# A decoder layer's branch gates: sixteen tiles of plain fp32 between the steps of softmax attention, in place of three-product tiles in the output stage

## The chip, the cores and the metric

The kernel runs on one core of a Trainium2 chip. A core has TensorE (PE in the rows; PEld is its loading of weights, which overlaps matmuls), VectorE (DVE), ScalarE (ACT), GpSimd (POOL) and SyncE (SP, which here only issues DMAs). Matmuls write to PSUM, whose eight banks are `ps[0]` to `ps[7]`. The metric is the device time of one execution in microseconds; lower is better.

## The reference

One layer: a hybrid mixer, then a mixture of experts. Batch 1, 512 tokens, width 1024. What the change touches is how the mixer's two branches are gated and merged:

```python
c_q, c_kv, k_rope, slab, gate_a, gate_b = _split(h @ w_in, IN_SIZES)
o_a = mla_branch(c_q, c_kv, k_rope, ...)     # 8 heads of 96, causal softmax, then @ w_o_mla
o_b = rwkv7_branch(slab, ...)                # ... then @ w_o
merged = sigmoid(gate_a) * o_a + sigmoid(gate_b) * o_b
return merged @ w_out                        # x = x + gate1 * that; then the experts
```

`gate_a` and `gate_b` are two 512 by 1024 products of `h` (512 by 1024) with 1024 columns each of `w_in`. They need only `h`, which is there before both branches begin.

## The kernel before

The program is a row of stages; each is a block of code with one instruction stream per engine, and no engine enters a stage before all have left the one ahead of it. The order within a stream is the order in which the code is written. Engines wait for each other by semaphores that count steps: `te.wait_ge(*act.at("tq33"))` lets TensorE wait until ScalarE has done the step named `tq33`. A wait holds everything behind it on that engine.

The stages are: conditioning (0 to about 130 us), projections, the RWKV recurrence (to about 368 us), latent attention (`phase_mla`, 368 to 487 us), the output stage (`phase_output`, 487 to 684 us), routing, and from about 750 us the experts.

Large weights come in chunks of 2 MB into a ring of three slots (`g.ring`); SyncE loads a chunk when its slot is free. `hT` holds `h` transposed: 8 tiles `k` of 128 features by 512 tokens.

**Latent attention** has a preparation and the softmax part. The preparation runs over four blocks `t` of 128 tokens:

- `up(t)` on TensorE (L1002, L1007): q into banks 0 and 1, k and v into banks 2 and 3.
- ScalarE copies these into `qk` and `v_tok` (L1104 to L1111), squares them (L1115), and after VectorE's sum over each head (L1178) takes the root (L1117).
- VectorE scales by the reciprocal (L1182), GpSimd multiplies by the norm weights (L1072), VectorE turns by the rotary angles (L1189 to L1192, the last step being `o2_`).
- TensorE transposes the 16 heads in four groups `tq{t}{j}` into banks 4 to 7 (L1019), one bank per group, and ScalarE copies them out (`turned(t)`, L1095) into `qkT`.

TensorE's order is `up(0)`, then for each `t`: `up(t + 1)`, `tq` of `t`. ScalarE's order for each `t` is: copies, square, root of `t`, and then `turned(t - 1)`.

The softmax part runs over 32 units `u` (four query blocks by eight heads; the key length grows from 128 to 512). In each unit TensorE computes `scores(u + 2)` (L1027, with the causal mask added by L1028), `turn(u)`, the transposes of the probabilities (L1036), and `values(u - 1)` (L1045). VectorE finds the maximum, ScalarE takes exponentials (L1132) and copies the transposed probabilities (L1127). Scores use banks 0 to 2, `turn` 3 and 4, `values` 5 and 6; bank 7 is idle. At the end 16 transposes of the outputs (L1062) give `oT`.

**The output stage** computes, in fp32, the two branch products `oa`, `ob` (eight tiles of 128 features by 512 tokens each, over 4 tiles of the inner dimension), then the gate tiles `ga`, `gb` (eight each, over 8 `k`), and then `w`, the product of `merged` with `w_out` (16 tiles of 128 by 256 over 8 `k`). Gates and `w` are computed from pairs of fp32r parts: both operands are split into a high part (ScalarE, L1304, L1327, L1324) and a rest (VectorE, L1351, L1356, L1368), and three products replace one. All matmuls of the stage have line L1269. ScalarE takes the sigmoid of each gate tile (L1313), VectorE multiplies (L1364) and adds (L1383). The first tile of `w` waits for each `k` of `merged`'s rest in turn (`s0` to `s7`).

## Times and profile before

| | |
|---|---|
| median of 3 runs | 1952.78 us (1951.27 to 1953.49) |
| the profiled execution | 1948.68 us, its span 1946.9 us |
| TensorE busy | 1824.0 us, 94% of the span |
| VectorE / ScalarE / GpSimd busy | 73% / 56% / 17% |
| mean granted TensorE clock | 0.962 of full |
| latent attention / output stage | 368 to 487 us / 487 to 684 us |

Times in a view are counted from the span's start. A busy TensorE isn't TensorE at its peak, since the end of each matmul is modelled and overlaps the next one's start; the distance between two starts says what a matmul costs. An fp32 matmul of two operands leaves two records, an fp32 transpose and an fp32r matmul one. In the chain that ended last nothing but TensorE has a share of 1% or more.

### The profile page before, as it was taken

The page shows a single profiled execution, that of the slowest core. Times are in us where ns is not written, and L with a number is a line of the kernel's source. Part 1 is how long each engine was busy: PE and PEld are TensorE (multiplying, and loading weights), DVE is VectorE, ACT ScalarE, POOL GpSimd, SP SyncE. Part 2 cuts the span into 40 slices and gives each one's busy share as a digit, 9 for nine tenths or more (in the row PEclk, how much of TensorE's full clock was granted, in tenths as well). Part 3 has the DMA queues.
Part 4 walks back from the last instruction along what each step waited for, and adds up shares of the span by engine and source line. Part 5 has one row for each costly group of instructions (what it writes and reads, how often), then busy time and mean ns, then how long its engine had stood idle before and what let it go on. Part 6 is the DMA issues. An engine that isn't in the chain of part 4 may idle for free.

```text
span 1946.9 us, 30583 instructions
## 1 busy us (share of the span) xinstructions
PE 1824.0 (94%) x11056; PEld 1411.0 (72%) x11056; DVE 1420.9 (73%) x1609; ACT 1090.1 (56%) x1175; POOL 339.9 (17%) x248
## 2 busy tenths in 40 slices
PE   5899999669999956999999999999999999999998
PEld 2444599348477954888888888888888888888883
DVE  3516833555234447999999999999999999999994
ACT  2014222355213124777777777777777777777771
POOL 4000240120000001131221221222212212213120
PEclk9999999779999956999999999999999999999998
DMA  9920000300131217999999999999999999999995
GB/s 343 353 79 0 1 4 4 151 6 1 43 130 44 87 57 273 377 368 371 365 369 373 365 369 367 368 366 368 371 369 366 369 372 369 370 365 369 371 363 223
DMA packets 247409, 500.39 MB, mean 257 GB/s; under 512 B 14730, under 2 KB 16839, under 8 KB 246131
## 3 DMA queue, kind: packets, MB, share of 16 engines
q1 hardware_dynamic: 235108, 480.87, 68.2%
q0 software_dynamic: 9648, 17.32, 2.4%
q10 hardware_dynamic: 2592, 1.31, 0.3%
q8 instruction: 47, 0.77, 0.2%
q14 instruction: 14, 0.11, 0.0%
HBM read 495.76 MB, written 21.51 MB: 266 GB/s over the span
## 4 chain that ended last, share of the span: by engine, by line
PE 61%; DVE 0%; ACT 0%; ACTq 0%; issue 0%
PE bank L1798 18%; PE bank L1796 18%; PE bank L1797 18%; PE bank L1793 2%; PE bank L1811 1%; PE bank L1783 1%; PE bank L1874 1%; PE bank L1868 1%; DVE sb_e_lo L1994 0%; ACT sb_e_hi L1880 0%; DVE sb_mod L2082 0%; DVE sb_mod L2085 0%; DVE sb_x L2087 0%; ACTq L1729 0%; DVE sb_x_lo L1991 0%; ACT sb_y L1890 0%
## 5 line engine op out<-in xcount | busy, mean ns | idle before, releaser
L1994 DVE TENSOR_TENSOR sb_e_lo<-sb_w_raw,sb_e_hi 128x2048 fp32r<-128x2048 f32 x388 | 875.7, 2285 | 1.8 <-ACT sb_e_hi L1880 1.8
L1880 ACT CAST sb_e_hi<-sb_w_raw 128x2048 fp32r<-128x2048 f32 x389 | 742.7, 1910 | 81.3 <-PE bank L1798 48.0
L1796 PE MATMUL bank<-sb_e_hi,sb_x_hi 128*128 128x512 f32 x1032 | 409.7, 397 | 0.0
L1798 PE MATMUL bank<-sb_e_hi,sb_x_lo 128*128 128x512 f32 x1032 | 404.5, 392 | 0.0
L1797 PE MATMUL bank<-sb_e_lo,sb_x_hi 128*128 128x512 f32 x1032 | 403.5, 391 | 0.0
L1965 POOL TENSOR_TENSOR sb_tick<-sb_ones 128x1 f32<-128x1 f32 x64 | 180.2, 2816 | 870.7 <-DVE sb_row L2063 697.2
L1798 PEld LDWEIGHTS bank<-sb_e_hi,sb_x_lo 128*128 128x128 f32 x1032 | 194.1, 188 | 42.3
L1797 PEld LDWEIGHTS bank<-sb_e_lo,sb_x_hi 128*128 128x128 f32 x1032 | 194.5, 188 | 40.1
L1796 PEld LDWEIGHTS bank<-sb_e_hi,sb_x_hi 128*128 128x128 f32 x1032 | 194.7, 189 | 36.4
L1796 PE MATMUL bank<-sb_e_hi,sb_a_hi 128*128 128x512 f32 x512 | 205.8, 402 | 0.0
L1798 PE MATMUL bank<-sb_e_hi,sb_a_lo 128*128 128x512 f32 x512 | 200.5, 392 | 0.0
L1797 PE MATMUL bank<-sb_e_lo,sb_a_hi 128*128 128x512 f32 x512 | 199.9, 390 | 0.0
L1798 PEld LDWEIGHTS bank<-sb_e_hi,sb_a_lo 128*128 128x128 f32 x512 | 96.1, 188 | 20.9
L1797 PEld LDWEIGHTS bank<-sb_e_lo,sb_a_hi 128*128 128x128 f32 x512 | 96.5, 188 | 18.4
L1796 PEld LDWEIGHTS bank<-sb_e_hi,sb_a_hi 128*128 128x128 f32 x512 | 96.3, 188 | 18.0
L1925 ACT ACTIVATE sb_a_hi<-bank 128x256 fp32r<-128x256 f32 x128 | 49.2, 384 | 94.9 <-PE bank L1811 94.9
L454 PE MATMUL bank<-sb_hT,sb_ring 128*128 128x512 f32 x224 | 96.5, 593 | 1.5 <-PEq L147 1.5
L2036 DVE SCALAR_TENSOR_TENSOR sb_a_lo<-bank,sb_a_hi 128x256 fp32r<-128x256 f32 x128 | 54.0, 422 | 50.3 <-ACT sb_a_hi L1925 50.3
L454 PEld LDWEIGHTS bank<-sb_hT,sb_ring 128*128 128x128 f32 x224 | 42.6, 190 | 55.3 <-issue 55.3
L1887 ACT ACTIVATE sb_mod<-bank 128x256 f32<-128x256 f32 x129 | 49.3, 382 | 49.2 <-PE bank L1798 49.2
L2001 DVE TENSOR_SCALAR sb_mod<-bank 128x256 f32<-128x256 f32 x129 | 54.2, 420 | 29.2 <-ACT sb_mod L1887 29.2
L1883 ACT CAST sb_x_hi<-bank 128x512 fp32r<-128x512 f32 x66 | 38.8, 587 | 55.9 <-PE bank L1783 55.9
(398 smaller groups left out, 2496.7 us busy)
## 6 DMA issues: line engine op xcount, KB each, us to landing
sb_w_raw<-in_w_gate_up_dram SPq DMA_DIRECT2D x262, 1024.0 KB, 6.8
sb_w_raw<-in_w_down_dram SPq DMA_DIRECT2D x128, 1024.0 KB, 7.2
sb_ring<-in_ada_w_dram SPq DMA_DIRECT2D x12, 2048.0 KB, 11.7
sb_ring<-in_w_in_dram SPq DMA_DIRECT2D x7, 2048.0 KB, 9.9
sb_x<-in_x_dram SPq DMA_DIRECT2D x2, 2048.0 KB, 13.3
sb_ring<-in_w_out_dram SPq DMA_DIRECT2D x2, 2048.0 KB, 7.8
sb_e_hi<-y_rows SPq DMA_DIRECT2D x4, 1024.0 KB, 8.3
sb_e_lo<-y_rows SPq DMA_DIRECT2D x4, 1024.0 KB, 15.7
```

The costliest lines, as they stand in the source:

```text
L454: mm = te.matmul(bank[name][:, 0:cols], lhsT, rhs, start=(n == 0), stop=(n == len(pairs) - 1))
L1793: te.matmul(out, g.bias_pick[:, :], g.bias[:, 256 * what:256 * what + 512], start=True, stop=False)
L1796: te.matmul(out, hi[:, k0 + k, :], w_hi, start=(first and k == 0 and what >= 2 * GU), stop=False)
L1797: te.matmul(out, hi[:, k0 + k, :], w_lo, start=False, stop=False)
L1798: mm = te.matmul(out, lo[:, k0 + k, :], w_hi, start=False, stop=(last and k == 3))
L1880: return sc.copy(g.e_hi[:, p % PARTS, :, :], raw(p))
L1887: return sc.activation(gated_c[:, n % 2, :], gate, ACT.Silu, scale=ALPHA)
L1925: sc.activation(g.a_hi[:, 2 * n:2 * n + 2, :], ps[bank][:, 0:2 * P].rearrange("p (k n) -> p k n", k=2), ACT.Copy, scale=1.0 / ALPHA).then_ ...
L1965: po.tensor_tensor(g.tick[:, i:i + 1], g.ones[:, 0:1], g.ones[:, 0:1], ALU.mult).then_inc(ticked, 1)
L1994: return ve.tensor_tensor(g.e_lo[:, p % PARTS, :, :], raw(p), g.e_hi[:, p % PARTS, :, :].bitcast(F32), ALU.subtract).then_inc(split_done[p ...
L2001: return ve.tensor_scalar(up_c[:, n % 2, :], ups(n), LIMIT + 1.0, 1.0 - LIMIT, ALU.min, ALU.max)
L2036: ve.scalar_tensor_tensor(g.a_lo[:, at, :], ps[bank][:, 0:2 * P].rearrange("p (k n) -> p k n", k=2), 1.0 / ALPHA, g.a_hi[:, at, :].bitcast ...
```

## The change

The ring's order of chunks changes: the four chunks of gate weights come before those of `w_o_mla` and `w_o`. In latent attention TensorE computes the sixteen gate tiles as plain fp32 products, each of 8 matmuls with 512 columns, all in bank 7. Four tiles are computed in the preparation, one whole tile per `t` between `up(t + 1)` and `tq` of `t`; ScalarE copies each out after `turned(t - 1)`. The other twelve are spread over the 32 units, three matmuls in each, between `scores(u + 2)` and `turn(u)`; the even ones are copied out by ScalarE, the odd ones by VectorE, at the end of the unit in which they finish. A tile's first matmul waits until the tile before it has left bank 7. Since bank 7 is taken, the 16 groups `tq` now go round three banks (4 to 6), so a group waits for the copy of the group three before it. The first four gate tiles are kept in `g.oT` and GpSimd copies them to `g.x` when the preparation is over. `g.x` and `g.mod` hold the preparation's small buffers first and the gates later, and `qkT` has a buffer of its own.

The output stage loses the gate tiles, the splitting of `hT` and the splitting of the gate weights. ScalarE takes sixteen sigmoids at its start; the tiles `oa` and `ob` are computed in turn, VectorE multiplies each from its bank with its gate, adds, and splits `merged` tile by tile as the products go on.

```diff
@@ ring_chunks
     chunks += [rows(a["w_in"], 0, MLA_IN)]
+    chunks += [rows(a["w_in"], GATES + 512 * j, GATES + 512 * j + 512) for j in range(4)]
     chunks += [rows(a["w_o_mla"], 0, D), rows(a["rwkv_w_o"], 0, D)]
-    chunks += [rows(a["w_in"], GATES + 512 * j, GATES + 512 * j + 512) for j in range(4)]
@@ phase_mla
+        def gate_steps(u):
+            return [(NT + n // KD, n % KD) for n in range(3 * u, 3 * u + 3)]
+        def ends(u):
+            return [i for i, k in gate_steps(u) if k == KD - 1]
@@ sync
-            for i in range(OA, OA + RING):
+            for i in range(GATE, GATE + RING):
                 load_chunk(g, sp, i)
+            for i in range(4):
+                sp.wait_ge(*pe.at(f"g{4 * i + 3}"))
+                load_chunk(g, sp, GATE + RING + i)
@@ tensor
+            def gate(i, k):
+                if k == 0:
+                    te.wait_ge(*chunk_loaded(g, GATE + i // 4))
+                    if i:
+                        te.wait_ge(*(vec.at(f"g{i - 1}") if i > NT and (i - 1) % 2 else act.at(f"g{i - 1}")))
+                at = slice(P * (i % 4), P * (i % 4) + P)
+                mm = te.matmul(ps[7][:, :], slot(g, GATE + i // 4)[:, k, at], g.hT[:, k, :], start=(k == 0), stop=(k == KD - 1))
...
             for t in ts:
                 if t + 1 < NT:
                     up(t + 1)
+                for k in range(KD):
+                    gate(t, k)
                 te.wait_ge(*vec.at(f"o2_{t}"))
                 for j in range(4):
-                    if t:
-                        te.wait_ge(*act.at(f"tq{t - 1}{j}"))
+                    if 4 * t + j >= 3:
+                        te.wait_ge(*act.at(tqs[4 * t + j - 3]))
                     for h in range(4):
-                        mm = te.transpose(ps[4 + j][0:QK, P * h:P * h + P], ...)
+                        mm = te.transpose(ps[4 + (4 * t + j) % 3][0:QK, P * h:P * h + P], ...)
...
             for u in units:
                 if u + 2 <= last:
                     scores(u + 2)
+                for i, k in gate_steps(u):
+                    gate(i, k)
                 turn(u)
@@ gpsimd
+            po.wait_ge(*act.at("tq33"))
+            for t in ts:
+                po.tensor_copy(gates[0][:, t, :], g.oT[:, t, :]).then_inc(*pool(f"g{t}"))
@@ scalar, for each t, and for each u
                 if t:
                     turned(t - 1)
+                sc.wait_ge(*pe.at(f"g{t}"))
+                sc.copy(g.oT[:, t, :], ps[7][:, :]).then_inc(*act(f"g{t}"))
...
                 if u:
                     probs_copy(u - 1)
+                for i in ends(u):
+                    if i % 2 == 0:
+                        sc.wait_ge(*pe.at(f"g{i}"))
+                        sc.copy(gates[i // KD][:, i % KD, :], ps[7][:, :]).then_inc(*act(f"g{i}"))
@@ vector, for each u
+                for i in ends(u):
+                    if i % 2:
+                        ve.wait_ge(*pe.at(f"g{i}"))
+                        ve.tensor_copy(gates[i // KD][:, i % KD, :], ps[7][:, :]).then_inc(*vec(f"g{i}"))
@@ phase_output, tensor
-            for x in "ab":
-                for i in ks:
-                    n = 4 * (x == "b") + i // 2
-                    te.wait_ge(*vec.at(f"p{n}"))
-                    at = slice(P * (i % 2), P * (i % 2) + P)
-                    w_hi, w_lo = g.g_hi[:, n % 2, :, at], g.g_lo[:, n % 2, :, at]
-                    product(f"g{x}{i}", [y for k in ks for y in ((w_hi[:, k, :], g.l_hi[:, k, :]), ...)])
@@ phase_output, scalar
+            for i in ks:
+                for j, x in enumerate("ab"):
+                    sc.activation(gates[j][:, i, :], gates[j][:, i, :], ACT.Sigmoid).then_inc(*act(f"s{x}{i}"))
@@ phase_output, vector
+            for i in ks:
+                for j, x in enumerate("ab"):
+                    ve.wait_ge(*pe.at(f"o{x}{i}"))
+                    ve.wait_ge(*act.at(f"s{x}{i}"))
+                    ve.tensor_tensor(gates[j][:, i, :], bank[f"o{x}{i}"][:, :], gates[j][:, i, :], ALU.mult).then_inc(*vec(f"o{x}{i}"))
+                ve.wait_ge(*vec.at(f"ob{i}"))
+                ve.tensor_tensor(merged[:, i, :], merged[:, i, :], gates[1][:, i, :], ALU.add).then_inc(*vec(f"m{i}"))
+                if i:
+                    merged_lo(i - 1)
+                if i in (2, 3):
+                    split_lo(i - 2)
+            merged_lo(KD - 1)
```

Three places show how the streams move. First TensorE in the preparation, from `up(1)` to `up(2)`; before (`sb_cT` by `sb_w_q` and `sb_w_kv` is `up`, `sb_ident` by `sb_qk` is `tq0`; `d_act` and `d_vec` are ScalarE's and VectorE's steps):

```order
L1002 MATMUL bank<-sb_w_q,sb_cT 128x384 [waits d_act]
L1002 MATMUL bank<-sb_w_q,sb_cT 128x384
L1002 MATMUL bank<-sb_w_q,sb_cT 128x384 [waits d_act]
L1002 MATMUL bank<-sb_w_q,sb_cT 128x384
L1007 MATMUL bank<-sb_w_kv,sb_cT 128x512 [waits d_act] x2
L1019 MATMUL bank<-sb_ident,sb_qk 96x128 [waits d_vec]
L1019 MATMUL bank<-sb_ident,sb_qk 96x128 x15
L1002 MATMUL bank<-sb_w_q,sb_cT 128x384 [waits d_act]
```

and with the change (`sb_x` by `sb_mod` is `up` now, `sb_hT` by `sb_ring` the gate tile):

```order
L1029 MATMUL bank<-sb_x,sb_mod 128x384 [waits d_act]
L1029 MATMUL bank<-sb_x,sb_mod 128x384
L1029 MATMUL bank<-sb_x,sb_mod 128x384 [waits d_act]
L1029 MATMUL bank<-sb_x,sb_mod 128x384
L1034 MATMUL bank<-sb_x,sb_mod 128x512 [waits d_act] x2
L1016 MATMUL bank<-sb_hT,sb_ring 128x512 [waits ring_in2]
L1016 MATMUL bank<-sb_hT,sb_ring 128x512 x7
L1048 MATMUL bank<-sb_ident,sb_qk 96x128 [waits d_vec]
L1048 MATMUL bank<-sb_ident,sb_qk 96x128 x11
L1048 MATMUL bank<-sb_ident,sb_qk 96x128 [waits d_act]
L1048 MATMUL bank<-sb_ident,sb_qk 96x128 x3
L1029 MATMUL bank<-sb_x,sb_mod 128x384 [waits d_act]
```

The tile of 8 matmuls stands between `up(1)` and `tq0`, and the last group of `tq0`, which waited for nothing of its own, now waits for ScalarE. The next place is ScalarE in the preparation, from the root of `t` = 0 to that of `t` = 1 with the copies behind it; before:

```order
L1117 ACTIVATE sb_ssn<-sb_ssn,sb_eps 128x16 [waits d_vec]
L1104 COPY sb_qk<-bank 128x384 [waits d_pe] x2
L1108 COPY sb_qk<-bank 128x4x64 [waits d_pe]
L1109 COPY sb_v_tok<-bank 128x256
L1108 COPY sb_qk<-bank 128x4x64 [waits d_pe]
L1109 COPY sb_v_tok<-bank 128x256
L1111 COPY sb_qk<-sb_mla_in 128x8x32
L1115 ACTIVATE sb_sqk<-sb_qk 128x1536 [waits d_vec,d_act]
L1117 ACTIVATE sb_ssn<-sb_ssn,sb_eps 128x16 [waits d_vec]
L1095 COPY sb_x<-bank 96x4x128 [waits d_pe] x2
L1095 COPY sb_mod<-bank 96x4x128 [waits d_pe] x2
```

and with the change (L1156 copies a gate tile out of bank 7, L1130 is what was L1095):

```order
L1152 ACTIVATE sb_ssn<-sb_ssn,sb_eps 128x16 [waits d_vec]
L1156 COPY sb_oT<-bank 128x512 [waits d_pe]
L1139 COPY sb_qk<-bank 128x384 [waits d_pe] x2
L1143 COPY sb_qk<-bank 128x4x64 [waits d_pe]
L1144 COPY sb_v_tok<-bank 128x256
L1143 COPY sb_qk<-bank 128x4x64 [waits d_pe]
L1144 COPY sb_v_tok<-bank 128x256
L1146 COPY sb_qk<-sb_mla_in 128x8x32
L1150 ACTIVATE sb_mod<-sb_qk 128x1536 [waits d_vec,d_act]
L1152 ACTIVATE sb_ssn<-sb_ssn,sb_eps 128x16 [waits d_vec]
L1130 COPY sb_qkT<-bank 96x4x128 [waits d_pe] x4
L1156 COPY sb_oT<-bank 128x512 [waits d_pe]
```

The copy of gate tile 0 stands ahead of all the copies of `t` = 1, and these ahead of the first copy of `tq0`. Last, TensorE in the softmax part, at a key length of 512; before, one unit:

```order
L1027 MATMUL bank<-sb_mod,sb_x 128x512 [waits d_act]
L1028 MATMUL bank<-sb_causal,sb_ident 128x128
L1036 MATMUL bank<-sb_ident,sb_qk 128x128 [waits d_act]
L1036 MATMUL bank<-sb_ident,sb_qk 128x128 x3
L1045 MATMUL bank<-sb_v_tok,sb_probT 128x64 [waits d_vec,d_act]
L1045 MATMUL bank<-sb_v_tok,sb_probT 128x64 x3
```

and with the change, two units, the second with the step from one gate tile to the next:

```order
L1056 MATMUL bank<-sb_qkT 128x512 [waits d_act]
L1057 MATMUL bank<-sb_causal,sb_ident 128x128
L1016 MATMUL bank<-sb_hT,sb_ring 128x512 x3
L1065 MATMUL bank<-sb_ident,sb_qk 128x128 [waits d_act]
L1065 MATMUL bank<-sb_ident,sb_qk 128x128 x3
L1074 MATMUL bank<-sb_v_tok,sb_probT 128x64 [waits d_vec,d_act]
L1074 MATMUL bank<-sb_v_tok,sb_probT 128x64 x3
L1056 MATMUL bank<-sb_qkT 128x512 [waits d_act]
L1057 MATMUL bank<-sb_causal,sb_ident 128x128
L1016 MATMUL bank<-sb_hT,sb_ring 128x512 x2
L1016 MATMUL bank<-sb_hT,sb_ring 128x512 [waits d_vec,ring_in2]
L1065 MATMUL bank<-sb_ident,sb_qk 128x128 [waits d_act]
```

Three gate matmuls stand between the scores and the transposes of every unit; where a new tile begins, its first matmul waits for the engine that empties bank 7.

## Rows read from the trace of the kernel before

**Rows 1.** Stretches: span, busy (instructions) of each engine, PEclk, DMA share, GB/s.

```profile
core 0: us, PE busy (x) PEld busy (x) DVE busy (x) ACT busy (x) POOL busy (x), PEclk, DMA share, GB/s
368.40:430.90 62.50, 34.36 (x124) 23.61 (x124) 29.34 (x63) 34.23 (x76) 14.29 (x5) 0.75 0.32 122
430.90:487.00 56.10, 54.33 (x384) 46.82 (x384) 29.25 (x128) 33.02 (x102) 0.00 (x0) 1.00 0.00 1
...
542.70:630.00 87.30, 87.24 (x385) 71.94 (x383) 34.17 (x31) 21.58 (x23) 0.00 (x0) 1.00 0.28 97
```

**Rows 2.** TensorE in order of time, preparation: start, duration, group [idle before].

```profile
386.38 1.88 PE L1007 MATMUL bank<-sb_w_kv,sb_cT 128*128 128x512 f32 x4
396.49 3.40 PE L1019 MATMUL bank<-sb_ident,sb_qk 128*96 128x128 f32 x16 [8.23 <-DVE sb_qk L1192]
399.72 2.75 PE L1002 MATMUL bank<-sb_w_q,sb_cT 128*128 128x384 f32 x8
...
406.34 3.58 PE L1019 MATMUL bank<-sb_ident,sb_qk 128*96 128x128 f32 x16 [2.16 <-DVE sb_qk L1192]
...
426.74 3.62 PE L1019 MATMUL bank<-sb_ident,sb_qk 128*96 128x128 f32 x16 [6.50 <-DVE sb_qk L1192]
431.04 0.49 PE L1027 MATMUL bank<-sb_mod,sb_x 96*128 96x128 f32 x2 [0.67 <-ACT sb_mod L1095]
```

**Rows 3.** ScalarE in order of time, preparation.

```profile
388.50 0.84 ACT L1104 COPY sb_qk<-bank 128x384 f32<-128x384 f32 x2
...
390.77 1.48 ACT L1115 ACTIVATE sb_sqk<-sb_qk 128x1536 f32<-128x1536 f32 x1
...
408.51 0.31 ACT L1117 ACTIVATE sb_ssn<-sb_ssn,sb_eps 128x16 f32<-128x16 f32 x1 [1.82 <-DVE sb_ssn L1178]
408.72 1.04 ACT L1095 COPY sb_x<-bank 96x512 f32<-96x512 f32 x2
```

**Rows 4.** VectorE in order of time, preparation.

```profile
406.72 1.75 DVE L1178 TENSOR_REDUCE sb_ssn<-sb_sqk 128x16 f32<-128x1536 f32 x1 [0.43 <-ACT sb_sqk L1115]
```

**Rows 5.** Half microseconds of the preparation; the last but two columns is PEclk.

```profile
399.00:399.50 0.50, 0.50 (x4) 0.48 (x3) 0.50 (x1) 0.50 (x2) 0.00 (x0) 0.51 0.00 0
...
409.50:410.00 0.50, 0.50 (x4) 0.45 (x3) 0.50 (x1) 0.50 (x2) 0.00 (x0) 0.77 0.00 0
```

**Rows 6.** TensorE in order of time, the last units and what follows.

```profile
472.40 1.08 PE L1027 MATMUL bank<-sb_mod,sb_x 96*128 96x512 f32 x2
...
474.82 1.08 PE L1027 MATMUL bank<-sb_mod,sb_x 96*128 96x512 f32 x2
...
481.79 0.65 PE L1036 MATMUL bank<-sb_ident,sb_qk 128*128 128x128 f32 x4 [0.69 <-ACT sb_qk L1132]
...
484.64 1.97 PE L1062 MATMUL bank<-sb_ident,sb_o_tok 128*128 128x128 f32 x16 [0.38 <-DVE sb_o_tok L1198]
```

**Rows 7.** TensorE in order of time, output stage.

```profile
487.69 27.70 PE L1269 MATMUL bank<-sb_oT,sb_ring 128*128 128x512 f32 x64 [1.09 <-PEq L940]
...
542.30 0.79 PE L1269 MATMUL bank<-sb_l_hi,sb_g_hi 128*128 128x512 f32 x1
...
629.55 0.39 PE L1269 MATMUL bank<-sb_l_hi,sb_g_lo 128*128 128x512 f32 x1
635.43 0.55 PE L1269 MATMUL bank<-sb_g_hi,sb_l_hi 128*128 128x256 f32 x1 [5.49 <-DVE sb_l_lo L1368]
```

**Rows 8.** The first 8 us of w, columns as in rows 1.

```profile
635.40:643.40 8.00, 7.97 (x53) 7.78 (x54) 4.11 (x7) 1.12 (x3) 0.00 (x0) 0.81 0.31 105
```

**Rows 9.** Groups of the output stage: count | busy us, mean ns | idle before.

```profile
L1313 ACT ACTIVATE sb_gated<-bank 128x512 f32<-128x512 f32 x16 | 9.6, 599 | 89.3 <-PE bank L1269 89.3
...
L1359 DVE COPY sb_mod<-bank 128x512 f32<-128x512 f32 x8 | 5.5, 691 | 41.8 <-PE bank L1269 41.8
```

**Rows 10.** VectorE in order of time, end of the output stage.

```profile
653.25 0.42 DVE L1395 TENSOR_TENSOR sb_gated<-bank,sb_mod 128x256 f32<-128x256 f32 x1 [13.75 <-DMA sb_mod<-mod_rows]
...
658.01 2.28 DVE L1351 TENSOR_TENSOR sb_g_lo<-sb_ring,sb_g_hi 128x2048 fp32r<-128x2048 f32 x1
```

More of the change, by code:

```diff
@@ L956, in phase_mla @@
                       + [n for t in ts for n in [f"{x}{t}" for x in ("q0_", "q1_", "kn0_", "vv0_", "kn1_", "vv1_", "kr", "sq", "sn")]
-                         + ([f"tq{t - 1}{j}" for j in range(4)] if t else [])] + names("tq3{}", 4) + [x for u in units for x in [f"ex{u}"] + ([f"pc{u - 1}"] if u else [])]
+                         + ([f"tq{t - 1}{j}" for j in range(4)] if t else []) + [f"g{t}"]] + names("tq3{}", 4) + [x for u in units for x in [f"ex{u}"] + ([f"pc{u - 1}"] if u else []) + [f"g{i}" for i in ends(u) if i % 2 == 0]]
                       + [f"pc{len(units) - 1}"] + names("ot{}", 4))
@@ L967, in phase_mla @@
         for t in ts:
-            pe_names += outs[4 * (t + 1):4 * (t + 2)] + tqs[4 * t:4 * t + 4]
+            pe_names += outs[4 * (t + 1):4 * (t + 2)] + [f"g{t}"] + tqs[4 * t:4 * t + 4]
         pe_names += ["s0", "s1"]
         for u in units:
-            pe_names += ([f"s{u + 2}"] if u + 2 < len(units) else []) + [f"pt{u}"] + ([f"o{u - 1}"] if u else [])
+            pe_names += ([f"s{u + 2}"] if u + 2 < len(units) else []) + [f"g{i}" for i in ends(u)] + [f"pt{u}"] + ([f"o{u - 1}"] if u else [])
         pe_names += [f"o{len(units) - 1}"] + names("ot{}", 4)
@@ L1224, in phase_output @@
         whole = ([P, KD, SEQ], F32R)
-        (g.g_hi, g.g_lo, g.l_hi, g.l_lo, g.gated) = g.sb(ctx, g_hi=piece, g_lo=piece, l_hi=whole, l_lo=whole, gated=([P, 2, 512], F32))
-        merged, sig_b = (buf[:, :, :].rearrange("p a (b n) -> p (a b) n", n=SEQ) for buf in (g.x, g.mod))
+        (g.g_hi, g.g_lo, g.l_hi, g.l_lo, g.gained) = g.sb(ctx, g_hi=piece, g_lo=piece, l_hi=whole, l_lo=whole, gained=([P, 256], F32))
+        gates = [buf[:, :, :].rearrange("p a (b n) -> p (a b) n", n=SEQ) for buf in (g.x, g.mod)]
@@ L1228, in phase_output @@
+        merged = gates[0]
         ks, ts = range(KD), range(NT)
         rows_in = g.sem(ctx, "rows_back")
-        tiles = [f"{x}{i}" for x in ("oa", "ob", "ga", "gb") for i in ks] + [f"w{t}{n}" for n in range(4) for t in ts]
-        pieces = [(GA + i // 2, i % 2) for i in range(4)] + [(GB + i // 2, i % 2) for i in range(4)] + [(WOUT + i // 2, i % 2) for i in range(4)]
-        through = [f"g{x}{2 * i + 1}" for x in "ab" for i in range(4)] + [f"w3{n}" for n in range(4)]
+        tiles = [f"o{x}{i}" for i in ks for x in "ab"] + [f"w{t}{n}" for n in range(4) for t in ts]
@@ L1240, in phase_output @@
-        evens = [x for n in range(4) for t in ts for x in ([f"w{t}{n}", f"x_w{t}{n}"] + ([f"p{n + 9}"] if t == 0 and n in (1, 2) else []))]
-        vec = g.steps(ctx, "e_vec", names("hT{}", 2) + names("ob{}", 4) + ["p0"] + names("ob{}", 8)[4:] + ["p1"]
-                      + [x for i in range(4) for x in (f"ga{2 * i}", f"ga{2 * i + 1}", f"p{i + 2}")] + both + names("s{}", 8) + evens)
+        act = g.steps(ctx, "e_act", [f"s{x}{i}" for i in ks for x in "ab"] + ["p0", "p1"] + names("m{}", 8) + ["p2", "p3"])
@@ L1243, in phase_output @@
+        vec = g.steps(ctx, "e_vec", [x for i in ks for x in [f"oa{i}", f"ob{i}", f"m{i}"] + ([f"s{i - 1}"] if i else []) + ([f"p{i - 2}"] if i in (2, 3) else [])] + ["s7"]
+                      + [x for n in range(4) for t in ts for x in ([f"w{t}{n}", f"x_w{t}{n}"] + ([f"p{n + 1}"] if t == 0 and n in (1, 2) else []))])
         block = ctx.enter_context(nc.Block())
         bank = {n: g.ps[j % 8] for j, n in enumerate(tiles)}
-        reader = {n: (act if n[0] == "g" or n[:2] == "oa" else vec) for n in tiles}
@@ L1247, in _ @@
         @block.sync
         def _(sp):
-            for i, s, last in ((OA, pe, "oa7"), (OB, pe, "ob7"), (GA, vec, "p1"), (GA + 1, vec, "p3"), (GB, vec, "p5")):
-                sp.wait_ge(*s.at(last))
-                load_chunk(g, sp, i + RING)
+            sp.wait_ge(*pe.at("oa7"))
+            load_chunk(g, sp, WOUT + 1)
             sp.wait_ge(*vec.at("s7"))
@@ L1263, in product @@
                 if j >= 8:
-                    te.wait_ge(*reader[tiles[j - 8]].at(tiles[j - 8]))
+                    te.wait_ge(*vec.at(tiles[j - 8]))
                 for n, (lhsT, rhs) in enumerate(pairs):
```

134 lines of the change are left out of this document (40 added, 94 removed).

## The prediction

> **What bounds the kernel now.** I read the page first, then the stretches, then each engine in order of time around the change. On the page TensorE is busy for 94% of the span and is the only engine with a share of 1% or more in the chain that ended last, so what counts is when TensorE starts and how long its rows are. The stretches [rows 1] show three regimes. In the preparation TensorE is busy 34.4 of 62.5 us and its clock is at 0.75: it is the one idle place. The softmax part, 56.1 us, has only 1.8 us of idle TensorE. The gates in the output stage, 87.3 us, have none.
>
> In the preparation the reader is to see a loop of 10 us: transposes start at 396.49 and 406.34 [rows 2], and each waits for the rotary step. The idle times ahead of the four groups are 8.23, 2.16, 2.50 (not shown) and 6.50 us, 19.4 together. That is where a gate tile seems free. In the softmax part two scores stand 2.42 us apart (472.40 and 474.82 [rows 6]) and no row between them carries an idle time.
>
> **What is removed.** The gates' fp32r products go: 384 of them, from 542.30 to 629.55 plus one distance of 0.23, which is 87.5 us [rows 7]. Then `w` started at 635.43, 5.65 us after the last gate product had been fed; this was the chain sigmoid, product, sum, split. After the change only multiply, add, two splits in line remain behind the last tile `ob7`: 4 VectorE operations of 0.69 (the size of [rows 9]) and about 0.35 for hand-overs, 3.1 us, of which the first seven `k` of `w` hide 7 x 3 x 0.12 = 2.5 (0.12 is a product of `w` at full clock: 53 of them in 8 us at 0.81 [rows 8]). 0.6 is left, so 5.05 us go. The gap also halved the clock: over the first 8 us of `w` it is 0.81, a loss of 8 x 0.19 = 1.5 us [rows 8], which goes with it. One thing is late next: VectorE can't start on `w` before the DMA of `mod_rows`, 17.8 us after `w`'s start now [rows 10] and about 17 us after the change, since that load is issued behind the last split; five tiles and a weight split later (7 us) it releases the third quarter of `w`, which TensorE reaches at 8 x 2.9 = 23 us. This is even; I take 0.2 us lost. Output stage: -87.5 - 5.05 - 1.5 + 0.2 = **-93.9 us**. The removed splits and copies on ScalarE and VectorE lay beside TensorE and bring nothing. The sixteen sigmoids moved to the start (16 x 0.6 [rows 9]) lie beside 54.6 us of branch products.
>
> **The price of a gate matmul.** The branch products are the same operation: 128 matmuls of 512 columns from 487.69 to 542.30 [rows 7], 0.427 us a record, 0.853 a matmul, 6.83 a tile. All sixteen cost 109.2 us where the fp32r ones cost 87.5.
>
> **Preparation.** A tile of 6.83 us fits the first idle time (8.23) and not the second and third. But the price is not set by TensorE's holes. ScalarE copies tile `t` out and only then takes the copies of `t + 1`; and the last group of `tq{t}` now waits for the first group's copy, which ScalarE makes only after the root of `t + 1`. So TensorE stops in every `t` until ScalarE has run a whole block. I follow it from the end E of a tile's matmuls. The copy ends at E + 0.8 (0.6, and 0.2 of hand-over). The copies and the square of `t + 1` take from 388.50 to 392.25, 3.75 [rows 3]. From VectorE's sum to the first copy of transposes is 408.72 - 406.72 = 2.0 [rows 3, 4]. That copy takes 0.55. With the small hand-overs TensorE goes on at E + 7.2; only three groups of transposes (1.4 at full clock) fill that. Then come four transposes (0.44), `up(t + 2)` (4.3, from 399.72 [rows 2]) and the next tile (6.83): a loop of 18.8 us in place of 10. The hole of nearly 6 us brings the clock down too. In the trace the clock was at its lower level of 1.2 GHz when TensorE began again at 396.49 and again at 406.34, and rose to 2.4 GHz at about 399.5 and 409.75 [rows 5], some 3.3 us later; so each such restart costs about 1.65 us, and the loop 20.4.
>
> `up(1)` ends at 386.38 + 1.72 = 388.1 [rows 2], so the tiles end at 394.9, 415.4, 435.8 and (no `up` in the last) 451.9. Behind the last come its copy and the copies of the last groups, 3.15 us: the first scores start at 455.0 instead of 431.04. **+24.0 us.** Bounds: 19.1 if the clock never falls; +9 if ScalarE could go on without the tile (only TensorE's own rows then); 1.3 if the tiles filled all 19.4 us of idle time and took the cold clock away with it (27.3 - 19.4 - 4 x 1.65). I take the chain, since its links are all rows.
>
> **Softmax part.** From the first scores to the last transposes it is 484.64 - 431.04 = 53.6 us [rows 2, 6]. 32 units x 3 matmuls x 0.853 is +81.9. What these hide is only where TensorE waited: 0.69 before the last unit [rows 6] and about 1.3 in the first eight units, 2.0 together. The upper bound is all that is not column time: a 128-column fp32 pass costs 0.213 by the price above, a unit of key length 128(t + 1) needs 2(t + 1) + 1 of these, so the 32 units need 192 x 0.213 = 41.0, which leaves 12.6. I stay near 2, because the distance of 2.42 us for 1.92 of columns is the same in unit after unit and no engine is waited for in it: it is work of small instructions, not a hole.
>
> Bank 7 is single. Eleven times a tile follows another; in eight of them the next matmul is issued at once, in three (tiles ending with the third matmul of a unit) over a microsecond of other work lies between. The eight wait for a copy: 0.60 on ScalarE or 0.69 on VectorE [rows 9], plus 0.1 of hand-over (0.67 idle for a copy of 0.58 before the first scores [rows 2]) and 0.17 by which a matmul's end lies behind its feeding: 0.87 and 0.96, together 7.3 us. Queued behind these waits on the copying engine are the next unit's maximum or exponential; TensorE needs these only a unit later, 3.2 us or more, so they cost nothing. If that cover failed, each of 12 ends would cost a chain of maximum, exponential and hand-overs, about 1.5 us. Softmax part: 81.9 - 2.0 + 7.3 = **+87.2 us**; bounds 76.6 and 107.
>
> The Trainium skill, Perfetto Trace Analysis, section Matmuls, asks for independent groups to rotate through banks so that emptying one overlaps the next; with a second bank the 7.3 would be nothing. The same page, Identifying the Most-Contended Engine, says that matmul busy time is a bad measure of headroom and the share of weight loads a better one: here that is 46.8 of 56.1 us, 83% [rows 1], so by the rule 9.3 us of the softmax part are free to be filled, not 2.0. It is the second rival below.
>
> Moved DMAs: the gate chunks are issued where `w_o_mla`'s were, at the stage's start at 368 us, and first used at 388; GpSimd's four copies lie in the softmax part, where it did nothing (0.00 [rows 1]). SyncE waits for tiles 3, 7, 11 and 15 in turn; the last load, of `w_out`, has the sixteen branch products as cover. These cost nothing.
>
> **Sum.** +24.0 + 87.2 - 93.9 = +17.3 us, on 1948.68 for the profiled execution, 1966.0. That execution lies 4.1 us under the median of the runs, so I forecast 1952.78 + 17.3 = 1970 us. The own range of this case is 1963 to 1977: clock loss in the preparation between none and 2.5 us a restart, the start of the softmax part at the lower clock or not, bank waits of 0.6 to 1.1 us.
>
> **Rivals.**
> 1. *Every hole is filled* (the other side). The tiles flow into TensorE's idle times without delaying ScalarE's block. Then the preparation costs 1.3 and the softmax part 81.9 + 7.3 - 12.6 = 76.6, the sum is -16 and the time 1937. For it: 19.4 us of idle time and a cold clock stand in the trace. Against it: ScalarE's order. It decides at the first scores: with my other terms the change breaks even if these start by 431.0 + 6.7 = 437.7 us. 0.10.
> 2. *The softmax part has 9.3 us of room*, the preparation as I say: 10.0 us, 1963. For it: loads of weights before short matmuls are partly exposed, and long matmuls may cover them. Against: a gate matmul stands beside only one or two of them. 0.12.
> 3. *Only TensorE's own rows count in the preparation*, +9 instead of 24: 1955. It needs ScalarE to be early, which the order excludes as I read it. 0.06.
> 4. *The copying engines hold the softmax part up*: 12 ends x 1.5 us more, 1988. For it: one engine carries exponentials, copies of probabilities and gate copies in one line. Against: two units of lookahead. 0.12.
>
> My forecast has 0.60. Leaving out the first and the upper part of the fourth, the range is 1958 to 1982. A measurement can tell 0.2%, 3.9 us, from no change. Slower by more: the forecast, 2, 4 and some of 3, together 0.85; within: 0.05; faster: 0.10.
>
> **What would show it.** In the profile after: first scores near 455 us and gate tiles some 20 us apart in the preparation, with TensorE idle about 5 us before the last group of each `tq`, released by ScalarE; a unit of key length 512 at 2.42 + 2.56 = 4.98 us; 0.7 us or so idle on eight gate matmuls; softmax part 141 us; `w` starting at once behind `ob7` with PEclk at 1.00. The forecast is wrong if the first scores start before 445, or if a unit takes less than 4.8 or more than 5.5 us away from the ends of tiles.

## The result, and the profile after

The changed kernel takes 1970.03 us (median of 6 runs, 1967.63 to 1973.17); the kernel before took 1951.77 in the runs beside it (1950.03 to 1953.49). The ratio is 1.0095, with a 95% interval of 1.0082 to 1.0108: slower by 18.3 us. The forecast was 1970.0. The profiled execution took 1970.16 us, 21.5 more than the profiled one of before; the difference to 18.3 is that the latter lay under its own median.

The page after, its head and part 1 (busy us, share of the span, instructions):

```profile
span 1968.4 us, 30291 instructions
PE 1848.5 (94%) x10928; PEld 1383.1 (70%) x10928; DVE 1395.8 (71%) x1597; ACT 1073.7 (55%) x1167; POOL 341.8 (17%) x252
```

TensorE's share is 94% as before. The page tells nothing of the change; the stretches do. These are the stretches after, columns as in [rows 1]: the preparation behind `up(1)`, the softmax part, the branch products, `w`.

```profile
388.90:456.10 67.20, 49.70 (x153) 25.90 (x151) 22.30 (x36) 22.41 (x49) 13.72 (x4) 0.87 0.02 4
456.10:598.70 142.60, 135.73 (x560) 79.26 (x560) 32.76 (x134) 36.95 (x103) 2.28 (x4) 1.00 0.13 45
602.00:656.60 54.60, 54.54 (x127) 24.28 (x128) 23.06 (x30) 17.40 (x26) 0.00 (x0) 1.00 0.05 17
656.60:704.30 47.70, 47.38 (x386) 46.38 (x384) 19.66 (x36) 4.43 (x3) 0.00 (x0) 1.00 0.32 125
```

The reader is to see two things. The gates' 87.3 us [rows 1] have no row any more, and `w` begins right behind the branch products. And the preparation has grown by almost as much as the matmuls that it took in: 27.3 us of them went in, the stretch is 24.2 us longer, TensorE still has 17.5 us without work there, and its clock is at 0.87.

Between marks that both traces have (the first scores, the first transposes of the attention output, the last product of `w`, which starts at 683.37 before and at 704.08 after), in us:

| stretch | before | after | difference | forecast |
|---|---|---|---|---|
| end of `up(1)` to first scores | 42.94 | 67.15 | +24.2 | +24.0 |
| first scores to output transposes | 53.60 | 142.68 | +89.1 | +87.2 |
| output transposes to the end of `w` | 198.73 | 105.28 | -93.5 | -93.9 |
| stage's start, and up to the end of `up(1)` | | | +0.9 | 0 |
| routing and experts | | | +0.8 | 0 |

The preparation after, TensorE in order of time; these rows answer to [rows 2].

```profile
388.97 7.03 PE L1016 MATMUL bank<-sb_hT,sb_ring 128*128 128x512 f32 x16
397.37 1.52 PE L1048 MATMUL bank<-sb_ident,sb_qk 128*96 128x128 f32 x12 [1.37 <-DVE sb_qk L1234]
402.95 0.64 PE L1048 MATMUL bank<-sb_ident,sb_qk 128*96 128x128 f32 x4 [4.06 <-ACT sb_qkT L1130]
403.43 4.44 PE L1029 MATMUL bank<-sb_x,sb_mod 128*128 128x384 f32 x8
...
409.42 7.03 PE L1016 MATMUL bank<-sb_hT,sb_ring 128*128 128x512 f32 x16
416.29 1.47 PE L1048 MATMUL bank<-sb_ident,sb_qk 128*96 128x128 f32 x12
423.40 1.09 PE L1048 MATMUL bank<-sb_ident,sb_qk 128*96 128x128 f32 x4 [5.64 <-ACT sb_qkT L1130]
...
430.16 7.03 PE L1016 MATMUL bank<-sb_hT,sb_ring 128*128 128x512 f32 x16
...
456.12 0.49 PE L1056 MATMUL bank<-sb_qkT 96*128 96x128 f32 x2 [0.81 <-ACT sb_qkT L1130]
```

The first three gate tiles start 20.5 and 20.7 us apart (forecast 20.4), and the last four of sixteen transposes are held by a copy of ScalarE, 4.06 us in the first block and 5.64 in the next two. ScalarE in order of time tells why that copy is late:

```profile
416.49 0.59 ACT L1156 COPY sb_oT<-bank 128x512 f32<-128x512 f32 x1 [12.14 <-PE bank L1016]
416.97 0.87 ACT L1139 COPY sb_qk<-bank 128x384 f32<-128x384 f32 x2
...
422.78 1.53 ACT L1130 COPY sb_qkT<-bank 96x512 f32<-96x512 f32 x3
```

It stands idle for 12.14 us ahead of the gate tile's copy (line 1156). The products that it wanted to copy next, line 1139, had been ready all that time. Then comes a whole block of work before the first transposed piece is copied at 422.78.

TensorE in the softmax part, answering to [rows 6]: a unit runs from one score row to the next.

```profile
568.56 1.88 PE L1016 MATMUL bank<-sb_hT,sb_ring 128*128 128x512 f32 x4
571.31 1.10 PE L1016 MATMUL bank<-sb_hT,sb_ring 128*128 128x512 f32 x2 [0.87 <-DVE sb_mod L1258]
...
573.52 1.08 PE L1056 MATMUL bank<-sb_qkT 96*128 96x512 f32 x2
...
574.66 2.74 PE L1016 MATMUL bank<-sb_hT,sb_ring 128*128 128x512 f32 x6
...
577.68 1.00 PE L1074 MATMUL bank<-sb_v_tok,sb_probT 128*128 128x64 f32 x8
578.52 1.08 PE L1056 MATMUL bank<-sb_qkT 96*128 96x512 f32 x2
...
586.44 1.96 PE L1016 MATMUL bank<-sb_hT,sb_ring 128*128 128x512 f32 x4 [0.77 <-ACT sb_mod L1176]
...
598.80 1.97 PE L1093 MATMUL bank<-sb_ident,sb_o_tok 128*128 128x128 f32 x16 [0.38 <-DVE sb_o_tok L1240]
```

From 573.52 to 578.52 are 5.00 us for a unit of key length 512 without a wait (forecast 4.98). In the unit ahead of it a tile ended after two matmuls and TensorE waited for VectorE to empty bank 7; at 586.44 it waited for ScalarE. Eight matmuls of the softmax part carry such an idle time, 0.77 us behind ScalarE's copy and 0.87 or 0.88 behind VectorE's. The last row is the first of the output transposes.

The start of `w`, answering to [rows 7]:

```profile
653.63 3.60 PE L1307 MATMUL bank<-sb_yT,sb_ring 128*128 128x512 f32 x8
656.66 0.68 PE L1307 MATMUL bank<-sb_g_hi,sb_l_hi 128*128 128x256 f32 x1
...
660.12 0.39 PE L1307 MATMUL bank<-sb_g_hi,sb_l_hi 128*128 128x256 f32 x1 [0.16 <-DVE sb_l_lo L1355]
```

There is no gap of 5.49 us any more, only 0.16 and a little more on the last two splits.

### The profile page after: what moved, and what is told of

It reads as the page before. It is cut to its first block, busy times and chain, and to the rows that moved or that the text cites. A ratio compares the mean times of both kernels' runs of the same rounds, so it can differ in the third digit from the quotient of the medians.

```text
span 1968.4 us, 30291 instructions
## 1 busy us (share of the span) xinstructions
PE 1848.5 (94%) x10928; PEld 1383.1 (70%) x10928; DVE 1395.8 (71%) x1597; ACT 1073.7 (55%) x1167; POOL 341.8 (17%) x252
## 4 chain that ended last, share of the span: by engine, by line
PE 60%; DVE 0%; ACT 0%; ACTq 0%; issue 0%
PE bank L1779 18%; PE bank L1777 18%; PE bank L1778 18%; PE bank L1774 2%; PE bank L1792 1%; PE bank L1764 1%; PE bank L1855 1%; PE bank L1849 0%; DVE sb_e_lo L1975 0%; ACT sb_e_hi L1861 0%; DVE sb_mod L2063 0%; DVE sb_mod L2066 0%; DVE sb_x L2068 0%; ACTq L1710 0%; DVE sb_x_lo L1972 0%; ACT sb_y L1871 0%
## 5 line engine op out<-in xcount | busy, mean ns | idle before, releaser
L1016 PE MATMUL bank<-sb_hT,sb_ring 128*128 128x512 f32 x256 | 119.3, 602 | 6.6 <-ACT sb_mod L1176 2.3
L454 PE MATMUL bank<-sb_hT,sb_ring 128*128 128x512 f32 x224 | 96.5, 593 | 1.5 <-PEq L147 1.5
L1016 PEld LDWEIGHTS bank<-sb_hT,sb_ring 128*128 128x128 f32 x256 | 46.2, 193 | 55.4 <-issue 55.4
L454 PEld LDWEIGHTS bank<-sb_hT,sb_ring 128*128 128x128 f32 x224 | 42.6, 190 | 55.3 <-issue 55.3
```

The lines of the kernel that those rows point to most:

```text
L454: mm = te.matmul(bank[name][:, 0:cols], lhsT, rhs, start=(n == 0), stop=(n == len(pairs) - 1))
L1016: mm = te.matmul(ps[7][:, :], slot(g, GATE + i // 4)[:, k, at], g.hT[:, k, :], start=(k == 0), stop=(k == KD - 1))
```

## The experiments

Eight kernels, all edits of the changed kernel. The questions: does ScalarE's order make the preparation's price, or TensorE's own rows, the clock, or the three banks of the transposes? Do the waits for bank 7 lie on the path? Has the softmax part any room? Where a time is said to be so much "less", that is against the 1970.03 of the changed kernel, which was not run again beside these kernels; the kernel before was, and gave 1951.77 beside the changed kernel, then 1951.63 (e1, e2, e4, e5) and 1951.12 (e3, e6, e7, e8). Each stretch is read from one profiled execution of its kernel.

**The gate tile's copy goes behind the next block's work (e1).**

```
             for t in ts:
                 ...  copies(t), square(t), root(t)
                 if t:
+                    tile_out(t - 1)          # copy of gate tile t - 1
                     turned(t - 1)            # copies of the transposed pieces
-                tile_out(t)
+            tile_out(3)
             turned(3)
```

> One edit on the changed kernel: in the preparation ScalarE copies gate tile t after it has served the next row block (copies, square, root), right ahead of the transposed pieces of block t, not ahead of the next block's copies. My theory: the 24.2 us between up(1) and the first scores come from this copy's place, which makes every block's preparation on ScalarE, VectorE and GpSimd begin only when the tile of the block before it is complete. Then the tiles fill the old gaps: row blocks lie about 12 to 14 us apart and not 20, the first scores come 18 to 19 us earlier than in the changed kernel (near 437.5), and the time falls to about 1951.4 (1949 to 1956). Rival, TensorE's own rows and its lower clock: the first scores stay near 456 and the time near 1970. Rival, the three banks through which the transposed pieces turn: the last group still waits 5 us for ScalarE in every block, and less than half of the 18.6 us comes back (1961 or more).

1949.25 us (1948.18 to 1950.83, 10 runs): 20.8 less, ratio to the kernel before 0.9992 [0.9982, 1.0001]. The whole slowdown is gone. TensorE's rows of this kernel:

```profile
400.33 0.64 PE L1048 MATMUL bank<-sb_ident,sb_qk 128*96 128x128 f32 x4 [1.44 <-ACT sb_qkT L1130]
...
405.11 7.03 PE L1016 MATMUL bank<-sb_hT,sb_ring 128*128 128x512 f32 x16
411.97 1.96 PE L1048 MATMUL bank<-sb_ident,sb_qk 128*96 128x128 f32 x16
413.77 2.75 PE L1029 MATMUL bank<-sb_x,sb_mod 128*128 128x384 f32 x8
...
418.07 7.03 PE L1016 MATMUL bank<-sb_hT,sb_ring 128*128 128x512 f32 x16
...
436.38 0.49 PE L1056 MATMUL bank<-sb_qkT 96*128 96x128 f32 x2 [0.82 <-ACT sb_qkT L1130]
```

The second and third tile lie 12.96 us apart without idle time between their rows (the first two 16.1), and the first scores start at 436.38. The same count of matmuls is there (153 records in that stretch in both kernels), so the rival "TensorE's own rows" falls. So does the rival that the three banks alone do it: they are still three, and their wait fell from 15.3 us over the blocks to the 1.44 of the first row. The clock was no cause of its own either: it stays up once the waits are gone. Here is the stretch from `up(1)` to the first scores, columns as in [rows 1]:

```profile
388.90:436.30 47.40, 43.84 (x153) 23.10 (x151) 22.20 (x36) 22.89 (x48) 13.77 (x4) 1.00 0.03 5
```

Its PEclk is 1.00 where the changed kernel had 0.87.

**A bank more for the transposed pieces (e4).** ScalarE's order stays.

```
-                    if 4 * t + j >= 3:
-                        te.wait_ge(*act.at(tqs[4 * t + j - 3]))
+                    if t:
+                        te.wait_ge(*act.at(tqs[4 * t + j - 4]))
+                    if j == 3:
+                        te.wait_ge(*act.at(f"g{t}"))
...
-  ps[4 + (4 * t + j) % 3]
+  ps[4 + j]      # and the next gate tile waits for tq{t}3's copy
```

> One edit on the changed kernel: ScalarE's order stays as it is, but the transposed pieces have four banks (the last group shares bank 7 with the gate tile, whose copy it waits for), so no group waits for a copy of the same row block. Theory: the 5.6 us wait ahead of each last group goes, but the next block's copies still start only after the tile; row blocks come to about 15.5 us apart, the first scores near 445 to 446 and the time to about 1959.5 (1957 to 1963). If the three banks were the whole cause, it would come to 1951; if they cost nothing, it would stay at 1970.

1962.93 us (1962.57 to 1965.58): 7.1 less, where 10.5 were expected; inside the range, at its edge. The first scores start at 449.26, not at 445 to 446. TensorE in order of time:

```profile
404.92 7.11 PE L1018 MATMUL bank<-sb_hT,sb_ring 128*128 128x512 f32 x16 [0.88 <-ACT sb_qkT L1134]
...
420.52 8.80 PE L1018 MATMUL bank<-sb_hT,sb_ring 128*128 128x512 f32 x16 [2.45 <-ACT sb_qkT L1134]
...
437.81 8.83 PE L1018 MATMUL bank<-sb_hT,sb_ring 128*128 128x512 f32 x16 [6.74 <-ACT sb_qkT L1134]
```

The second and third tile start 15.6 us apart, as expected (15.5). The wait has moved and become shorter: from the last transposes to the next gate tile, which shares the bank with them. Behind it the matmuls take 8.80 and 8.83 us and not 7.03, and that is the clock:

```profile
404.90:408.10 3.20, 3.18 (x8) 1.53 (x9) 0.04 (x1) 0.00 (x0) 3.08 (x1) 1.00 0.00 0
420.50:423.70 3.20, 3.18 (x4) 1.30 (x5) 0.04 (x1) 0.00 (x0) 3.08 (x1) 0.55 0.02 5
437.80:441.00 3.20, 3.19 (x4) 1.49 (x5) 0.03 (x1) 0.00 (x0) 3.09 (x1) 0.50 0.00 0
```

After 0.88 us idle the clock was granted in full (1.00); after 2.45 and 6.74 us it was at 0.55 and 0.50 over the first 3.2 us, which is its lower level, 1.2 GHz, for nearly all and for all of that time. Twice 1.8 us is what my expectation lacked. With four banks TensorE still can't pass ScalarE's order, and that order is the cause: once it is changed (e1), the three banks cost 1.4 us of waiting. But as long as it stands they have a part in its price. From the end of `up(1)` to the first scores are 59.9 us here and 67.15 with three banks, so the fourth bank took back 7.3 of the 24.2 us. Four banks that share nothing with the gate tile were not tried.

**Tiles that end with a unit (e2), and both edits together (e3).**

```
-            return [(NT + n // KD, n % KD) for n in range(3 * u, 3 * u + 3)]
+            share = (3, 3, 2, 3, 3, 2, 4, 4)
+            at = 24 * (u // 8) + sum(share[:u % 8])
+            return [(NT + n // KD, n % KD) for n in range(at, at + share[u % 8])]
```

> One edit on the changed kernel: the gate matmuls of eight units are dealt as 3, 3, 2, 3, 3, 2, 4, 4 and not three each, so that every tile ends with a unit and the transposes, values and scores stand between it and the next tile's first write to bank 7. The count of matmuls stays. Theory (eight waits of 0.94 to 1.04 us for the copy out of bank 7): 7.9 us less in the softmax part (near 134.8 from 142.7), time about 1962 (1960.5 to 1964). Rival, those waits only stand where another engine's wait would stand otherwise: no change, 1970.

1961.43 us (1960.42 to 1963.29): 8.6 less. The softmax part lies between these two rows of TensorE:

```profile
456.54 0.49 PE L1058 MATMUL bank<-sb_qkT 96*128 96x128 f32 x2 [0.82 <-ACT sb_qkT L1132]
...
591.09 1.97 PE L1095 MATMUL bank<-sb_ident,sb_o_tok 128*128 128x128 f32 x16 [0.38 <-DVE sb_o_tok L1242]
```

It went from 142.68 to 134.55 us, that is 8.13, 1.02 for each of the eight waits (forecast 0.87 and 0.96). So these waits lay on the path.

> The two edits of the late copy and of the tiles that end with a unit, together on the changed kernel. Each alone took off 20.8 and 8.6 us of the median (19.7 and 8.1 in the stretches of the profile). If they are independent, as my theory has it: first scores near 436.4, softmax part 134.6, time 1941 (1939.5 to 1943), about 10 us below the kernel before. If one makes room for the other's wait: above 1944.

1941.05 us (1939.34 to 1942.45): 29.0 less, where the two edits alone gave 20.8 and 8.6, together 29.4. First scores at 435.65, softmax part 134.55. The two edits add up, so they are independent, and the version is faster than the kernel before: ratio 0.9947 [0.9933, 0.9961].

**What the softmax part charges for a gate matmul (e6, e7, e5).** None of the twelve tiles, one matmul a unit, and four a unit (all sixteen tiles).

```
# e6                                   # e7
range(0 * u, 0 * u + 0)                range(1 * u, 1 * u + 1)
# e5: no tile in the preparation, no copy through oT, none on GpSimd
return [(n // KD, n % KD) for n in range(4 * u, 4 * u + 4)]
```

> The changed kernel without the twelve gate tiles of the softmax part (they are left out altogether; the four of the preparation stay). It measures what the gates cost there. Theory (all of their matmuls and the bank waits lie on the path): the softmax part goes from 142.7 back to 53.6 and the time to about 1881 (1879 to 1883). Rival (part of them was paid by another slowdown, for example of the clock or the copies, that goes with them): the softmax part still differs from 53.6.

> The changed kernel with one gate matmul a unit in the softmax part and not three (32 matmuls, four tiles that end with a unit; the other eight tiles are left out). It asks what the first matmul of a unit costs. Theory (TensorE has no room there): 32 x 0.853 = 27.3 us above the kernel without any, less at most 2: softmax part 79 to 81, time about 1907. Rival (TensorE has 9.3 us of room between the steps, which the first matmuls would fill before anything is paid): softmax part 71.6, time about 1899.

> One edit on the changed kernel: no gate tile in the preparation, all sixteen between the steps of softmax attention, four matmuls a unit, each tile ending with a unit (so no wait for bank 7, no copy through the attention output's buffer and none on GpSimd). Theory: the preparation is as before the change (24.2 us less), the softmax part takes its old 53.6 plus 128 x 0.853 = 109.2, less at most 2 us hidden, 161 to 163 and not 142.7: time about 1965 (1963 to 1967). Rival, TensorE had 9.3 us of room between the softmax steps: 1956.5 to 1958. Rival, the copying engines hold up a fuller softmax part: above 1970.

e6 and e7 leave tiles out, so their output is not the layer's, and SyncE loads the later chunks behind other steps in them. The times were 1878.43 us (e6), 1909.80 (e7) and 1968.11 (e5). That of e6 is 0.6 us below its range; its softmax part is what was expected, and latent attention started 1.9 us earlier in its profiled execution than in that of the changed kernel (365.54 against 367.43, ScalarE's first row). The softmax part took 53.59 us without a tile, to a hundredth what it took before the change; 162.34 with all sixteen, so 108.75 for 128 matmuls, 0.850 each. The first and the last scores of key length 512 in each of the three, e6, e7 and e5 in turn (one fence each):

```profile
483.44 1.08 PE L1057 MATMUL bank<-sb_qkT 96*128 96x512 f32 x2
499.45 1.08 PE L1057 MATMUL bank<-sb_qkT 96*128 96x512 f32 x2
```

```profile
507.69 1.08 PE L1057 MATMUL bank<-sb_qkT 96*128 96x512 f32 x2
529.72 1.08 PE L1057 MATMUL bank<-sb_qkT 96*128 96x512 f32 x2
```

```profile
537.49 1.08 PE L1054 MATMUL bank<-sb_qkT 96*128 96x512 f32 x2
577.55 1.08 PE L1054 MATMUL bank<-sb_qkT 96*128 96x512 f32 x2
```

Seven units lie between the two rows: 2.287, 3.147 and 5.723 us a unit. (The first three of the seven are shorter, since part of their other work still belongs to the block before with its shorter keys; the other four are 2.42, 3.28 and 5.85 us, and the 2.42 is that of [rows 6].) The first gate matmul of a unit costs 0.860 us, the three further ones 0.859 each. So nothing of the first is free at this key length, and over the whole part a gate matmul costs 0.850: the rival of 9.3 us of room falls.

The softmax part of e7 as a whole took 85.23 us, outside the 79 to 81 expected. That was my edit: its tiles read weights that are loaded only behind tile 3, and TensorE waited for them once, then ran at the lower clock. The row of TensorE, and the stretch behind it:

```profile
459.29 2.08 PE L1017 MATMUL bank<-sb_hT,sb_ring 128*128 128x512 f32 x2 [4.05 <-DMA sb_ring<-in_w_in_dram]
```

```profile
459.20:462.20 3.00, 2.91 (x7) 1.78 (x8) 0.00 (x0) 0.59 (x3) 0.00 (x0) 0.50 0.00 0
```

Less 4.05 and half of the 3.0 us at a clock of 0.50, 79.7 are left. The median of e5 is above its range (1963 to 1967) by 1.1 us. Its stretches give what was expected: 24.3 us less in the preparation (first scores at 432.07), 19.7 more in the softmax part. Its four runs scatter from 1964.5 to 1970.4, a little wider than those of the changed kernel (5.5 us) and narrower than those of the kernel before beside it (6.9). The mean granted clock goes with them, 0.964 in the shortest and 0.959 in the longest, and the profiled execution is the shortest; why it varies is open.

**The preparation's idle time filled (e8).** What e1 still pays, as I read it, is that each tile of 6.83 us stands in a hole of another size. This version, on top of the tiles that end with a unit:

```
+        # in the stage before, once the last products have read the ring
+        sp.wait_ge(*pe.at("eg3"))
+        for i in range(GATE, GATE + RING): load_chunk(g, sp, i)
...
+        fills = ([(1, k) for k in range(KD)],        # behind up(1)
+                 [(2, k) for k in range(4)],         # behind up(2)
+                 [(2, k) for k in range(4, KD)],     # behind up(3)
+                 [(3, k) for k in range(KD)])        # ahead of the last transposes
+        for k in range(6): gate(0, k)                # ahead of the first transposes
         ...  the first transposes
+        for k in range(6, KD): gate(0, k)
         ...
-                for k in range(KD):
-                    gate(t, k)
+                for i, k in fills[t]:
+                    gate(i, k)
         # ScalarE: tile 0 ahead of the sine, 1 and 2 behind the squares of
         # blocks 1 and 3, tile 3 ahead of the last transposed pieces
```

> The tiles that end with a unit, and the preparation's four tiles dealt over TensorE's own idle stretches: the weights of the gates are loaded in the stage before, once its last products have read the ring; six matmuls of the first tile go ahead of the first transposes (where TensorE waited 10.2 us), its last two behind them; the second tile stands behind up(1), the third in two halves behind up(2) and up(3), the fourth ahead of the last transposes; ScalarE copies each tile behind a square or ahead of transposed pieces. Theory: the preparation now costs next to nothing, first scores at 427 to 432 as with no tile there (432.1), and the warm clock may take a few us off the transposes; softmax part 134.6; time about 1935 (1931 to 1938). Rival, cold clock: the first tile's matmuls run at the lower clock and push the first transposes back by 2 us or more, and the gain over the version with both edits is under 3 us.

1932.25 us (1931.69 to 1935.53), ratio to the kernel before 0.9908 [0.9892, 0.9923], 37.8 less than the changed kernel. TensorE in order of time:

```profile
366.52 8.09 PE L1017 MATMUL bank<-sb_hT,sb_ring 128*128 128x512 f32 x12 [3.76 <-PEq L614]
374.45 1.47 PE L1026 MATMUL bank<-sb_ident,sb_x 128*128 128x128 f32 x12
...
401.74 3.60 PE L1017 MATMUL bank<-sb_hT,sb_ring 128*128 128x512 f32 x8
...
427.31 0.49 PE L1067 MATMUL bank<-sb_qkT 96*128 96x128 f32 x2 [0.81 <-ACT sb_qkT L1146]
```

The first scores start at 427.31, 3.7 us earlier than in the kernel before, though 27.3 us of matmuls more lie ahead of them. Of these 3.7 us, 2.8 are the stage's own earlier start in this execution (366.50 against 369.31, ScalarE's first row), so the preparation itself is 0.9 us shorter than with no tile in it. The rival had the clock right and the price wrong: the first six matmuls did take 8.09 us and not 5.1, the first 3.0 us of them at a clock of 0.50. But they took that loss mostly where TensorE would have stood idle. The first transposes began 1.5 us later behind the stage's start than in the changed kernel, they took 1.47 us and not 2.82, and the gain over e3 is 8.8 us, where the rival allowed less than 3. From the end of `up(1)` on, TensorE waits for 4 us in all, so the preparation is now bound by TensorE's rows.

## Why the prediction was right, step by step

- **The number, and what of it is luck.** The mechanism of each stretch held, but that 1970.03 fell on the forecast 1970 is luck. Between the two profiled executions the change is +21.5 us, not the +17.3 of my sum: the terms came out 0.2, 1.9 and 0.45 us above their forecasts, and 1.7 us lie where I forecast nothing. On the other side, I took the kernel before at 1952.78, 4.1 us above its profiled execution; over six runs its median is 1951.77, 3.1 above. Between the medians the change is +18.3, 1.0 more than forecast, on a start that is 1.0 lower.
- **Output stage, -93.9: measured -93.45.** All three parts were seen: no gates, no gap ahead of `w`, and PEclk at 1.00 over its first 8 us where [rows 8] have 0.81. No run takes them one by one, but the traces divide them: gates and gap were 93.1 us (542.30 to 635.43 [rows 7]) and are gone, the branch products take 54.6 us in both, and `w` took 47.94 us from its first to its last product and now takes 47.42. In `w` I had forecast 0.7 less (0.6 - 1.5 + 0.2), and 0.52 came. The wait that I put at 0.2 us behind the load of `mod_rows` was there: TensorE lost about 0.4 us ahead of the third quarter of `w` (681.06), where it had lost about 0.3 before. VectorE began on `w` 17.3 us after `w`'s start (I had written about 17):

```profile
673.96 0.42 DVE L1376 TENSOR_TENSOR sb_gained<-bank,sb_mod 128x256 f32<-128x256 f32 x1 [13.90 <-DMA sb_mod<-mod_rows]
```

- **Price of a gate matmul, 0.853.** Measured 0.850 to 0.860 in the softmax part (e5, e6, e7). The prediction calls the rows it reads 128 matmuls; they are 128 records of 64 matmuls, and its 0.427 a record and 0.853 a matmul are right.
- **Preparation, +24.0: measured +24.2.** The mechanism is shown, not only argued: with ScalarE's copy moved (e1) the stretch costs 4.5 us more than before and not 24.2. The links were right too: from the end of the second tile's rows (416.29) to the next transposes (423.40) are 7.1 us, forecast 7.2; a loop took 20.5 and 20.7. The reading rested on one point: a hole on TensorE is free only if what goes in does not hold an engine that works toward the hole's end.
- **The bound of +9** for "TensorE's own rows alone" stands without a working, and it was too high: e1 shows 4.5. I had left out that the filled holes keep the clock up, so that 16 transposes take 1.96 us and not 3.4 to 3.6; over four blocks that is about 6 us, enough for the difference.
- **Softmax part, +87.2: measured +89.1.** Two terms were a little small. What TensorE's waits hide of the 81.9 us is 0.9 and not 2.0 (134.55 - 53.59 = 80.96 in e2), and the bank waits are 8.1 and not 7.3. Both together are the 1.9 missing. The 1.02 us of a bank wait come from both copies: from when the next matmul could have started to when it did are 0.94 us behind ScalarE's and 1.05 behind VectorE's.
- **The rival with 9.3 us of room.** In the softmax part without gates weight loads are busy for 45.08 of 53.60 us (84%), yet the first matmul put into a unit costs its full 0.860 us. By the Trainium skill, Perfetto Trace Analysis, section Identifying the Most-Contended Engine, the share of weight loads would have been the measure of room; here the measurement decides against it. My reading, which no run tests apart, is that these loads belong to short matmuls which follow one another without a wait, and that a long matmul among them is no cover for them.
- **The rotation of banks** (the Trainium skill, Perfetto Trace Analysis, section Matmuls): the trace agrees that one bank costs a wait where the next group follows at once, 1.02 us at each of eight turns; the three turns with other work between carry none. Here it took no second bank to lose it; other work of the same engine between two tiles is as good (e2).
- **Rivals 1 and 4.** "Every hole is filled" was wrong for this order, and its half on the preparation is right for another: e8 makes it true, at 0.9 us less than without tiles where the rival had 1.3 more. Its other half stays wrong. It put the softmax part at +76.6 with the bank waits; without them e8 still pays 81.0, so that the 1932 of e8 does not bear out the rival's 1937. The copying engines did not hold the softmax part up, with three gate matmuls a unit or with four (2.287 and four times the 0.860 of the first are 5.727 us a unit, and e5 has 5.723).
- **Not forecast:** +0.9 us up to the end of `up(1)` and +0.8 in routing and experts. The first is the sum of -1.87 (the stage starts earlier) and +2.74: TensorE had the same rows and the same 10.17 us idle, but ran `up(0)` at the lower clock. The earlier start and the 0.8 us need not come from the change: over the profiled executions of the kernels with the same code ahead of this stage its start lies between 365.5 and 369.0 us, and behind `w` all ten take between 1263.4 and 1265.2.

## What to carry to other kernels

Before work is put into an engine's idle time, find out which engine ends that idle time, and whether the new work or its copy out stands in that engine's queue ahead of the step that is waited for. If it does, the idle time is not filled but pushed back: here 27.3 us of matmuls that fitted mostly into holes cost 24.2. Here the remedy was to move one copy in the copying engine's order, and to fill a hole with as many matmuls as fit in it, not with whole tiles.
